# Input projections as three one-pass products of split operands, in another order, and end sums in PSUM

## The diff under test

- `w_in` tiles and the modulated rows are split into float32r high and low parts (ScalarE rounds, VectorE subtracts), and each k step is three products: high by high, high by low, low by high.
- The tiles run in the order V, K, a, g, Fourier, Q. V is now computed like the others and turned by 6 transposes a head; V and K are written to DRAM and read back before attention.
- The Fourier work, the convolution's statistics and its pointwise map stand behind Q; the taps of the convolution run beside the last 12 tiles.
- At the end the first expert row, scaled, and the residual are summed by TensorE in PSUM, VectorE adds the second with the row's sum, ScalarE takes the squares; the last block's rows go out from a buffer of their own.

```diff
-        hT = at(0, KD, NT)
+        lat = at(0, KD, S)
+        ctxT = at(64, KD, C)
...
-                for k in range(KD):
-                    if n_in[0] == 1:
-                        pe.wait_ge(lat_modulated, k + 1)
-                    mm = nc.tensor.matmul(bank[b][:, :], ring[:, s, k, :], hT[:, k, 0:S], start=(k == 0), stop=(k == KD - 1))
-                    if with_ctx:
-                        mm = nc.tensor.matmul(bank[2 + b][:, 0:C], ring[:, s, k, :], hT[:, k, S:NT],
-                                              start=(k == 0), stop=(k == KD - 1))
-                mm.then_inc(ring_used[s], 1)
+            def in_tile(n, with_ctx):
+
+                u = n % 2
+                taken[3 * u] += 1
+                pe.wait_ge(w_split, n + 1)
+                pe.wait_ge(tile_bank_free, n + 1)
                 for k in range(KD):
+                    if n == 0:
+                        pe.wait_ge(x_split, 2 * k + 2)
+                    for i, (w, x_, c_) in enumerate(((in_hi_r[u], lat_hi_r, ctx_hi_r), (in_hi_r[u], lat_lo_r, ctx_lo_r), (in_lo_r[u], lat_hi_r, ctx_hi_r))):
+                        mm = nc.tensor.matmul(bank[u][:, :], w[:, k, :], x_[k // 4][:, k % 4, :], start=(k == 0 and i == 0), stop=(k == KD - 1 and i == 2))
+                        if with_ctx:
+                            mm = nc.tensor.matmul(bank[2 + u][:, 0:C], w[:, k, :], c_[k // 4][:, k % 4, :], start=(k == 0 and i == 0), stop=(k == KD - 1 and i == 2))
+                mm.then_inc(ring_used[3 * u], 1)
+
+            def turn_values(h):
+
+                pe.wait_ge(v_copied, 2 * h + 2)
+                if h >= 1:
+                    pe.wait_ge(v_added, h)
+                for t in range(TS + TC):
+                    mm = nc.tensor.transpose(bank[6 + t // 4][:, (t % 4) * P:(t % 4 + 1) * P], vT[:, t * P:(t + 1) * P], ident)
+                mm.then_inc(v_turned, 1)
...
+            for kind, _, n_it in PHASES:
+                for j in range(2 * n_it):
+                    in_tile(n, kind in ("v", "k"))
+                    if n in (8, 16, 24):
+                        mod_turn(1 + n // 8)
+                    if n < 2 * MOD_IT:
+                        for q in range(2):
+                            mod_tile(3 * (n % 2) + 1 + q, N_MOD01 + 2 * n + q)
+                    elif n == 2 * MOD_IT:
+                        mod_turn(5)
+                    if kind == "v":
+                        turn_values(j)
+                    n += 1
...
+                if k >= 1:
+                    act.wait_ge(lat_modulated, k)
+                    nc.scalar.copy(lat_hi_r[(k - 1) // 4][:, (k - 1) % 4, :], lat[:, k - 1, :]).then_inc(x_hi_ready, 1)
+                    act.wait_ge(ctx_modulated, k)
+                    nc.scalar.copy(ctx_hi_r[(k - 1) // 4][:, (k - 1) % 4, :], ctxT[:, k - 1, :]).then_inc(x_hi_ready, 1)
...
+            def in_low(n):
+
+                dve.wait_ge(w_hi_ready, n + 1)
+                v.tensor_tensor(in_lo_r[n % 2], ring[:, 3 * (n % 2), :, :], in_hi_r[n % 2].bitcast(F32), ALU.subtract).then_inc(w_split, 1)
...
+                pool.dma_start(v_cols[:, :, h * P:(h + 1) * P], V_part[:, h, :, :]).then_inc(v_spilled, 16)
...
+                pool.dma_start(k_dram[h], KT_part[:, h, :]).then_inc(k_spilled, 16)
...
+            sp.dma_start(KT, k_dram.rearrange("h p n -> p h n")).then_inc(kv_in, 16)
...
+            sp.dma_start(V, v_dram.rearrange("(t p) n -> p t n", p=P)).then_inc(kv_in, 16)
...
+            def weighed(t, stationary, src, first):
+
+                for q in range(4):
+                    mm = nc.tensor.matmul(bank[4 * ((t + 1) % 2) + q], stationary, src[:, q * 512:(q + 1) * 512], start=first, stop=not first)
+                return mm
...
+            for t in range(TS):
+                pe.wait_ge(token_rows_in[t], 16 + 64)
+                weighed(t, diag0[:, t, :], Y[:, t, 0, :], False).then_inc(z_begun, 1)
+                if t < TS - 2:
+                    pe.wait_ge(z_summed, t + 1)
+                    weighed(t + 2, ident, X1b[:, t + 2, :], True)
...
-                gp.tensor_tensor(Y[:, t, 0, :], Y[:, t, 0, :], X1b[:, t, :], ALU.add).then_inc(res_done, 1)
```

More of the change, by code:

```diff
@@ L74, in rounded @@
         def rounded(name, kb, *shape):
-            with nc.sbuf_tensor(f"below_{name}", [P, int(kb * 256)], F32), \
-                    nc.sbuf_tensor(name, [P, math.prod(shape)], F32R) as r:
+            with ExitStack() as place:
+                if kb:
+                    place.enter_context(nc.sbuf_tensor(f"below_{name}", [P, int(kb * 256)], F32))
+                r = place.enter_context(nc.sbuf_tensor(name, [P, math.prod(shape)], F32R))
                 return r[:, :].rearrange("p (a b) -> p a b", b=shape[-1])
@@ L86, in build @@
         w_lo_r = [rounded(f"w_low{i}", 48 + 8 * i, KD, P) for i in range(6)]
+        lat_lo_r = [rounded(f"lat_low{i}", 8 * i, 4, S) for i in range(4)]
+        lat_hi_r = [rounded(f"lat_high{i}", 32 + 8 * i, 4, S) for i in range(4)]
+        ctx_lo_r = [rounded(f"ctx_low{i}", 64 + 4 * i, 4, C) for i in range(4)]
+        ctx_hi_r = [rounded(f"ctx_high{i}", 144 + 4 * i, 4, C) for i in range(4)]
+        in_hi_r = [rounded(f"in_high{u}", 80 + 8 * u, KD, P) for u in range(2)]
+        in_lo_r = [rounded(f"in_low{u}", 96 + 24 * u, KD, P) for u in range(2)]
         arena = stack.enter_context(nc.sbuf_tensor("arena", [P, ARENA], F32))
@@ L100, in build @@
         sem = lambda name: stack.enter_context(nc.semaphore(name))
-        bank = [stack.enter_context(nc.psum_tensor(f"bank{i}", [P, 512], F32)) for i in range(8)]
+        banks = stack.enter_context(nc.psum_tensor("banks", [P, 8 * 512], F32))
+        bank = [banks[:, i * 512:(i + 1) * 512] for i in range(8)]
         row_dram = nc.dram_tensor("normed_rows", (4 * S, D // 4), F32, kind="Internal").ap()
@@ L131, in build @@
         ident, ones, upper = cst("ident"), cst("ones"), cst("upper")
-        fill_i = at(144, NB).bitcast(I32)
-        hT = at(0, KD, NT)
[L136 to L146, removed]
+        fill_i = at(56, NB).bitcast(I32)
+        lat = at(0, KD, S)
+        ctxT = at(64, KD, C)
+        ring = at(96, 6, KD, P)
+        ring_row = at(96, 6, D)
+        ring_out = at(48, 6, KD, P)
+        xn = at(144, 6, D)
+        uT = at(160, NF, S)
+        ab = at(48, TS, NF, 2 * P)
+        dft_s = at(0, TS, 2, S)
+        yT = at(80, NF, S)
+        wf = at(88, NF, S)
+        wpw = at(32, NCV, S)
+        cmean, crstd = at(24, S), at(26, TS)
+        rope_at = {"k": 160, "q": 64}
+        rope_raw = {n: at(kb, 2, S) for n, kb in rope_at.items()}
+        rope_swap = {n: at(kb + 4, 2, S) for n, kb in rope_at.items()}
+        vT = at(160, NT)
+        bv_b = at(163, HEADS * P)
+        V_part = at(168, HEADS, TS + TC, P)
+        KT_part = at(168, HEADS, NT)
         V = at(96, TS + TC, HEADS * P)
@@ L153, in build @@
         conv = at(176 + NCV * UW / 256, NCV, S)
-        bv_b = at(176, HEADS * P)
-        mod_row = [at(kb, S) for kb in (158, 156, 158, 102, 182, 184)]
+        mod_row = [wr.rearrange("p k n -> p (k n)")[:, 0:S] if i != 1 else at(167, S) for i in range(6)]
         AT = at(0, 2, 6, S)
@@ L244, in build @@
         lnf_b = at(128, 2, D)
+        diag0 = at(144, TS, P)
+        sq = at(148, D)
+        zsum_f, zneg, zvar, zroot = (at(146 + i / 16, TS, 1) for i in range(4))
         consts_in = sem("consts_in")
@@ L291, in build @@
         dve_max = sem("dve_max")
-        v_tile_out = sem("v_tile_out")
+        x_hi_ready = sem("x_hi_ready")
+        x_split = sem("x_split")
+        v_copied = sem("v_copied")
+        v_turned = sem("v_turned")
+        v_added = sem("v_added")
+        v_spilled = sem("v_spilled")
+        k_spilled = sem("k_spilled")
+        kv_in = sem("kv_in")
         lam_out = sem("lam_out")
@@ L411, in load, with load_out @@
                 sp.dma_start(ring[:, s, :, :], src).then_inc(ring_full[s], 16)
+            def load_out(m):
+                sp.wait_ge(ring_used[m % 6], wo_fills[m % 6] + m // 6 + 1)
+                sp.dma_start(ring_out[:, m % 6, :, :], w_out[m]).then_inc(ring_full[m % 6], 16)
             for n in range(N_MOD01):
                 load(n % 6, w_mod[n], n // 6 + 1)
[L415 to L429, removed]
-            sp.dma_start(wr.rearrange("p k n -> p (k n)"), w_r).then_inc(consts_in, 16)
+            j0 = 0
+            for _, tile0, n_it in PHASES:
+                n_mod = min(n_it, MOD_IT - j0)
+                with sp.Fori(0, n_mod) as j:
+                    for s in range(6):
+                        if s % 3 == 0:
+                            src = w_in[bass.ds(j * 2 + (tile0 + s // 3), 1), :, :]
+                        else:
+                            src = w_mod[bass.ds(j * 4 + (N_MOD01 + 4 * j0 + s - 1 - s // 3), 1), :, :]
+                        load(s, src.rearrange("o p n -> p (o n)"), j + (j0 + filled(s) + 1))
+                for j in range(n_mod, n_it):
+                    for u in range(2):
```

(198 more changed lines are left out.)

285 lines of the change are left out of this document (100 added, 185 removed).

## The program it belongs to

```python
hl = _modulate(_layernorm(xl), mod_l[0], mod_l[1])            # 512 rows
hc = _modulate(_layernorm(xc), mod_c[0], mod_c[1])            # 256 rows
fl, al, gl, ql, kl, vl = _split_groups(hl @ w_in[i] + b_in[i])   # 512+512+512+1024+1024+1024 columns
pkv = hc @ w_in[i][:, OFF_K:] + b_in[i][OFF_K:]               # context: K and V only
mix_l = concat([_fourier_mix(fl), _conformer_conv(al, gl), att_l]) @ w_out[i]
xl = _ln_affine(ALPHA * xl + mod_l[2] * mix_l, ln_a_g[i], ln_a_b[i])
y_l = _hier_moe(_modulate(_layernorm(xl), mod_l[3], mod_l[4]), ...)
xl = _ln_affine(ALPHA * xl + mod_l[5] * y_l, ln_f_g[i], ln_f_b[i])
```

## The kernel as it stood

| what | value |
|---|---|
| time, median of 3 runs | 2178.42 us (2176.69 to 2181.18) |
| the profiled execution, its own time | 2184.9 us |
| span of the profiled execution | 2182.7 us |
| TensorE (PE) busy | 1851.3 us, 85% |
| VectorE, ScalarE, GpSimd busy | 586.6, 338.4, 311.6 us |
| PE busy in 90 to 300, 300 to 500, 600 to 700 us | 203.54, 198.46, 100.00 us |
| share of the transfer engines in the same stretches | 0.58, 0.37, 0.36 |
| a modulation tile's product, L526, 656 records | 82.3 us busy |
| a transpose of 128 x 128, L551, 96 records | 14.0 us busy |
| splitting one weight tile: rounding (L1039), rest (L1197) | 1904 ns, 2283 ns |
| one tap of the convolution, L1162, 128x512 | 742 ns |
| end: GpSimd addition L1614, statistics of one row tile L1268 | 5.88 us, 2.48 us |

### One profiled run, no edit

The page is one execution under the profiler, slowest core; times in us unless marked ns, Lnnn a source line. Parts: engine busy times, 40 slices in busy tenths (PEclk is TensorE's granted clock), DMA queues, the critical chain, the costliest instruction groups (busy, mean ns, idle before and its releaser), DMA issues. The chain is left out here.

```text
span 2182.7 us, 26402 instructions
## 1 busy us (share of the span) xinstructions
PE 1851.3 (85%) x9874; PEld 918.0 (42%) x9875; DVE 586.6 (27%) x1066; ACT 338.4 (16%) x669; POOL 311.6 (14%) x311
## 2 busy tenths in 40 slices
PE   3799999999999999999999774875986858998850
PEld 0244444445556477555788672221321222332320
DVE  4000059000000001898422443121211111222118
ACT  0320011220211000566322040000000000000001
POOL 1000008310211000000000122110210111221115
PEclk8999999999999999799999956997987979999985
DMA  9974532540433211100421255998999998999954
GB/s 405 395 292 183 209 137 80 227 175 20 191 146 155 96 64 60 56 1 1 170 82 57 116 205 197 399 397 323 397 398 401 396 396 319 400 384 398 396 201 160
DMA packets 145255, 495.87 MB, mean 227 GB/s; under 512 B 11632, under 2 KB 11648, under 8 KB 111024
## 3 DMA queue, kind: packets, MB, share of 16 engines
q1 hardware_dynamic: 135968, 473.51, 56.0%
q0 software_dynamic: 9040, 21.54, 2.7%
q10 hardware_dynamic: 192, 0.05, 0.0%
HBM read 478.78 MB, written 25.44 MB: 231 GB/s over the span
## 5 line engine op out<-in xcount | busy, mean ns | idle before, releaser
L858 PE MATMUL bank<-arena 128*32 128x512 f32 x3072 | 375.5, 638 | 127.5 <-DMA arena<-in_w_up 125.6
L572 PE MATMUL bank<-arena 128*128 128x512 f32 x896 | 414.3, 599 | 2.5 <-ACT arena L937 2.5
L858 PEld LDWEIGHTS bank<-arena 128*32 128x32 f32 x3072 | 98.4, 114 | 358.3 <-issue 355.4
L572 PEld LDWEIGHTS bank<-arena 128*128 128x128 f32 x896 | 169.0, 191 | 174.8 <-issue 166.6
L879 PE MATMUL bank<-arena 128*32 128x512 f32 x1568 | 180.9, 601 | 2.4 <-DMA arena<-in_w_down 1.3
L678 PE MATMUL bank<-arena 128*128 128x256 f32 (+1 forms) x608 | 167.3, 436 | 0.8 <-DVE arena L1182 0.8
L1446 DVE COPY arena<-bank 128x512 f32<-128x512 f32 x48 | 33.2, 693 | 446.3 <-PE bank L858 446.3
L526 PE MATMUL bank<-arena 128*32 128x512 f32 x768 | 106.0, 657 | 46.8 <-DMA arena<-in_w_mod 46.8
L678 PEld LDWEIGHTS bank<-arena 128*128 128x128 f32 x608 | 114.8, 190 | 53.1 <-issue 37.7
L707 PE MATMUL bank<-mix_high,w_high 128*128 128x512 f32 x256 | 102.3, 399 | 2.7 <-DVE w_low L1197 1.9
L707 PE MATMUL bank<-mix_high,w_low 128*128 128x512 f32 x256 | 100.6, 393 | 0.0
(11 more groups left out here) (272 smaller groups left out, 1878.8 us busy)
## 6 DMA issues: line engine op xcount, KB each, us to landing
arena<-in_w_mod SPq DMA_DIRECT2D x96, 1024.0 KB, 8.1
arena<-in_w_down SPq DMA_DIRECT2D x88, 1024.0 KB, 14.6
arena<-in_w_gate SPq DMA_DIRECT2D x88, 1024.0 KB, 14.4
arena<-in_w_up SPq DMA_DIRECT2D x88, 1024.0 KB, 15.2
arena<-in_w_in SPq DMA_DIRECT2D x36, 1024.0 KB, 4.8
arena<-in_w_out SPq DMA_DIRECT2D x16, 1024.0 KB, 5.0
arena<-expert_rows SPq DMA_DIRECT2D x16, 512.0 KB, 10.1
arena<-in_x SPq DMA_DIRECT2D x4, 1024.0 KB, 10.0
```

What stands on the lines that cost most here:

```text
L572: mm = nc.tensor.matmul(bank[b][:, :], ring[:, s, k, :], hT[:, k, 0:S], start=(k == 0), stop=(k == KD - 1))
L858: mm = nc.tensor.matmul(bank[2][i * B:(i + 1) * B, :], xgT[:, k, :], WGU[s][:, c, n, kk * DE:(kk + 1) * DE], start=(k < 2), stop=(k >= KD ...
```

## Measured

Faster: a run takes 5.2% less time than it did.

| | before | after |
|---|---|---|
| median | 2177.66 us (2176.69 to 2181.18) | 2065.95 us (2060.27 to 2070.04) |
| ratio | | 0.9482, interval 0.9457 to 0.9508 |
| span of the profiled execution | 2182.7 us | 2064.9 us |

The account below looks back on a forecast made before the run. Between 90 and 870 us the columns that TensorE streams were taken to bound the kernel. The terms summed as 2178 - 176 (products) + 13 (first tile) + 7 (transposes) - 6 (end) + 4 (waits) = 2020 us, range 2000 to 2050 us.

Parts of the forecast that it names:

- the price of the products: Input projections on TensorE: the removed products were put at 640 us, the three-pass ones at 464 us, 176 us less.
- The way to a slower kernel: One-pass stream granted half the clock: 464 us become about 930 us, kernel near 2480 us; slower was given 0.03.
- The projections cost 640 us today: Old input projections: 414.3 us for 28 latent tiles, 167.3 us for V, about 59 us for K's context half.
- A one-pass product starts every 219 ns: New input projections, 512-column passes: 36 tiles x 48 passes at 219 ns, priced from the output projection, are 378 us.
- A pass of 256 columns takes 112 ns, as the weight load does not hold it back: New input projections' 768 passes of 256 columns: 112 ns each, 86 us together.
- 13 us lost before the first tile: Before the first tile: ScalarE's scaling and two roundings take some 29 us where scaling and tile took 15, adding 13 us.
- Splitting and the detour through DRAM are hidden: Weight splitting (1.9 us ScalarE, 2.3 us VectorE) hides under a 12 us tile, V's and K's detour under Fourier work.
- Transposes of V 7 us, small new waits 4 us: Added on the path: 48 transposes of V cost 7 us, and small new waits lose 4 us.
- The end, "6 us gained": Kernel's end: GpSimd addition (5.9 us) and statistics (2.5 us a tile) go, half-clocked full f32 products come: 6 us gained.

## Looking back

### Why the prediction was wrong, and what was right

**The main cause of the gain** is that a k step of the input projections needs three passes of TensorE where the full float32 product takes the time of four. A tile with 512 latent columns takes 11.1 us in place of 13.9, one of K with the context 17.2 in place of 20.8, and the input projections together hold TensorE for 501.4 us in place of 616.7. With the full products put back alone, in the new order and with the new end, the kernel took 2175.36 us against 2178.77 before and 2065.95 after. With one of the three products left out it took 1943.32 us in a single run.

The direction and the mechanism were forecast; the size was not. The forecast was 2020 us and the measured time 2065.95. The step that failed is the price of the products, on both sides: the old ones were put at 640 us and held TensorE for 616.7, and the new ones were put at 464 us and took some 494, without what the first tile lost. Of the 158 us that the sum takes off, the traces show 117.8 and the medians 111.7. The way to a slower kernel, a one-pass stream at half the clock, did not occur: the granted clock of the first stretch is 0.99. Step by step:

- **"The projections cost 640 us today"**: mis-sized by 23 us. That number came from a group's busy time (414.3 us for the latent tiles), which counts each product to its end, while the next has already begun. 21 of the 24 us too many are in K's eight tiles, where the products with the context stand between the latent ones and both groups are counted while they overlap. From start to start the latent tiles are 13.93 us, 390 us in all, and the whole is 616.7 us.
- **"A one-pass product starts every 219 ns"**: mis-sized by 21 us. 100 us of the output projection were divided by their 457 products, but 32 of those are transposes of 128 columns that stand between the projection's own. The projection's products started every 227 ns even then (1139.85, 1140.08, 1140.30, 1140.53 us in the trace before), and the new ones start every 227 ns too, or 231 ns with the slower start of each tile. On 1728 passes that is 21 us.
- **"A pass of 256 columns takes 112 ns, as the weight load does not hold it back"**: the passes took 119 ns in V's tiles and 126 ns in K's, 8 us more in all. With the context's products cut to 128 columns such a pass took 113 ns, so there is a floor, most likely the weight load, at just about the number that was used. What was missed is that 256 columns lie above that floor: 107 ns of streaming at 2.4 GHz and the 14 ns that a pass of 512 columns takes beyond its streaming (227 for 213) make about 121 ns, an estimate. Why K's passes take 7 ns more than V's stays open.
- **"13 us lost before the first tile"**: nearly right. TensorE waits 7.7 us for the first split rows and takes 23.7 us for the first tile where a normal one takes 16.8; the first tile starts 3.7 us later than before, 10.6 us lost in all.
- **"Splitting and the detour through DRAM are hidden"**: right. TensorE waits 1.4 us in all for a split weight tile, and the waits of TensorE show none for V and K to come back from DRAM. Left with two products a step it would wait 24.3 us for VectorE.
- **"Transposes of V 7 us, small new waits 4 us"**: both somewhat too high. The transposes take 0.6 us in each of V's eight tiles, 5.0 us; all that is left of the first stretch became 1.4 us longer.
- **The end, "6 us gained"**: 6.6 us in the traces. With the old sums put back alone the kernel took 2073.91 us and its end 75.9 us in place of 68.7. The number was right in part by luck. The new sums were expected on a half-clocked TensorE; the granted clock was 0.81 on the mean over that stretch, so it was slowed only in part. And with the old sums one addition of VectorE beside GpSimd's took 6.5 us in place of 2.4, which the forecast didn't have.
- Not forecast: attention and output projection are 5.7 us shorter in the trace after. They are so with the full products put back as well (478.1 us), so they don't need the split. It isn't shown to be the rearrangement either: attention alone took 182.8 us before and between 177.9 and 181.1 us in five traces with the new order, at granted clocks of 0.90 and 0.91 to 0.93.

23 us of price too high before and 21 + 8 us too low after, less some 13 us of the other terms (the 5.7 us of attention among them), make the 40 us between the two sums. The other 6 us of the miss are the 7 us by which the profiled execution before lies above its median, less 1 us after.

The rest of the rearrangement is no gain by itself. The new end is worth 8.0 us by the medians, all but the split together only 3 us (2178.77 - 2175.36), so the new order and the detour seem to cost about 5 us; no run has them alone.

The Trainium skill, "TensorE: Matmul & The Clock Gate", section "Back-to-back issue gap", gives N/2.4 + 2.5 ns for the gap of a product by itself at full clock, 216 ns at 512 columns. The trace does not agree for the one-pass products (227 ns), and nearly does for a pass of a full float32 product (13.93 us / 64 = 218 ns); the measured number decides. By the page's figure the new tiles would have come out 1728 x 15 ns = 26 us cheaper, an estimate.

### What to carry to other kernels

Trading a four-pass product for three one-pass products is worth less than a quarter of the time: here 115 of 617 us, 19%. The 39 us that are missing to a quarter are, by the measured tiles, about 13 ns more for each of 1728 passes of 512 columns (9 ns of it in the steady stream, the rest at the start of a tile), 14 ns more for each of 768 passes of 256 columns, and 5 us at the slow first tile. Take prices of tiles from the starts of successive groups in the timeline, not from a group's busy time (overlaps are counted to both) and not from a count of instructions in a window (other shapes are counted in). Where a short product with weights of its own stands between long ones, there is a floor below which fewer columns save nothing: here it took 113 ns with 128 columns, and products of a single column stood 112 ns apart.

### What the runs showed of the hardware

- A float32r pass of 512 columns starts 227 ns after the last at a granted clock of 1.00: in the output projection of both kernels (0.21 and 0.17 of the transfer capacity in use) and in the new input projections (0.5). A pass of a full float32 product takes 218 ns.
- Alternating products of 512 and 256 columns take 0.357 us a pair in K's tiles and 0.350 us in V's, of 512 and 128 columns 0.343 us in both, 512 alone 0.227 us: cutting a short product from 256 to 128 columns saves 7 to 14 ns of the 53 that streaming would give.
- Where GpSimd's addition of 128 x 2048 elements ran beside VectorE's, one VectorE operation took 6.5 us in place of 2.4 us, in the kernel before and with the old end put back.
